# Expert-row gathers that wait for the landing of an earlier gather: three places ahead, and two for the last twelve

**Trace summary.** How to read it: one execution, slowest core, us unless ns; L and a number is a source line. 1 busy time by engine, 2 the same in 40 slices (tenths; PEclk the granted TensorE clock), 3 DMA queues, 4 the chain that set the end, 5 groups by cost and what they waited for, 6 DMA issues and landing times. The chain is left out here.

```text
span 463.2 us, 7466 instructions; the slowest of 8 cores (457.2 to 463.2 us)
## 1 busy us (share of the span) xinstructions
PE 348.4 (75%) x3110; PEld 174.7 (38%) x3110; DVE 193.1 (42%) x449; ACT 140.5 (30%) x276; POOL 93.8 (20%) x79
## 2 busy tenths in 40 slices
PE   1799999899999999999656770057556695799463
PEld 0354347374677555442212330013212271237121
DVE  3400262413322111100201547979999959950003
ACT  1421212112121211120002310179977754542000
POOL 1000000000000000000000288288323314864000
PEclk9999999999999999978665675557865556799857
DMA  8999999999999999999999999999999999999981
GB/s 194 336 341 342 340 340 335 316 339 335 337 346 333 342 339 324 335 342 345 338 329 344 313 325 341 343 340 340 341 333 337 338 337 332 333 337 329 342 292 43
DMA packets 22148, 150.17 MB, mean 324 GB/s; under 512 B 3080, under 2 KB 3496, under 8 KB 4279
## 3 DMA queue, kind: packets, MB, share of 16 engines
q1 hardware_dynamic: 12384, 87.17, 56.1%
q0 software_dynamic: 9360, 62.22, 39.7%
q10 hardware_dynamic: 370, 0.30, 0.3%
HBM read 154.31 MB, written 0.26 MB: 334 GB/s over the span
## 5 line engine op out<-in xcount | busy, mean ns | idle before, releaser
L1642 PE MATMUL bank<-same_row,laid_coefs 128*96 128x512 bf16 (+3 forms) x144 | 52.1, 504 | 35.9 <-DVE same_row L1208 34.0
L1107 DVE CUSTOM_DVE_ANT_0 rows<-rows,x_rep 128x2048 f32<-128x2048 f32 x32 | 73.1, 2290 | 14.0 <-DMA rows<-peer_u,pick_row 14.0
L791 ACT ACTIVATE unread<-same_row 128x2048 uint8<-128x2048 bf16 (+15 forms) x48 | 65.8, 1371 | 30.0 <-DVE same_row L1208 29.4
L593 POOL DMA_INDIRECT rows<-peer_u,pick_row x32 | 46.8, 1463 | 57.2 <-DVE pick_row L1153 46.7
L589 POOL DMA_INDIRECT rows<-peer_v,value_row x31 | 40.9, 1319 | 52.3 <-DVE pre L1107 40.0
L1663 PE MATMUL bank<-rows,row_coef 128*32 128x256 f32 x512 | 38.6, 437 | 11.4 <-DMA rows<-peer_v,value_row 10.6
L1642 PEld LDWEIGHTS bank<-same_row,laid_coefs 128*96 128x96 bf16 x144 | 19.6, 159 | 69.2 <-issue 54.7
L564 POOL TENSOR_TENSOR rms<-rms,mhalf 128x4 f32<-128x4 f32 x1 | 1.0, 1017 | 180.2 <-DVE rms L1045 180.2
L1586 PE MATMUL bank<-laid_ids,ones 128*128 128x512 f32 x16 | 12.3, 942 | 27.9 <-ACT laid_ids L772 27.9
L1489 PE MATMUL bank<-probsT,h 128*128 128x512 f32 (+2 forms) x72 | 31.6, 565 | 0.0
L1605 PE MATMUL bank<-ring,h1T 128*32 128x256 f32 x256 | 23.3, 528 | 9.8 <-DMA ring<-w_query 6.6
(11 more groups left out here) (219 smaller groups left out, 383.2 us busy)
## 6 DMA issues: line engine op xcount, KB each, us to landing
ring<-w_q SPq DMA_DIRECT2D x16, 1024.0 KB, 31.6
ring<-w_v SPq DMA_DIRECT2D x16, 1024.0 KB, 31.2
ring<-w_out SPq DMA_DIRECT2D x16, 1024.0 KB, 17.4
ring<-w_query SPq DMA_DIRECT2D x16, 1024.0 KB, 31.9
ring<-w_k SPq DMA_DIRECT2D x12, 1024.0 KB, 32.9
ring<-w_k_rot SPq DMA_DIRECT2D x4, 1024.0 KB, 21.4
h<-x SPq DMA_DIRECT2D x4, 512.0 KB, 8.2
keysT<-keys_t SPq DMA_DIRECT2D x1, 1024.0 KB, 21.2
```

What stands on the lines that cost most here:

```text
L593: nc.gpsimd.indirect_dma_start(rows[g % ROW_SLOTS][:], None, peer_u, bass.IndirectOffsetOnAxis(pick_row[:, k:k + 1], 0)).then_inc(row_in[g ...
L791: nc.scalar.activation(unread[n % 2][:, 0:(last - first) * P], same_part(j, half, first, last).rearrange("p k q -> p (k q)"), ACT.Copy, ac ...
L1107: nc.vector.tensor_tensor_reduce(u_rows[:], u_rows[:], x_rep[:], 1.0, 0.0, ALU.mult, ALU.add, pre[:, k:k + 1]).then_inc(dotted, 1)
L1642: ins = nc.tensor.matmul(bank[g][0:PARTS * OWN, (lo - g * BUNCH) * P:], laid_coefs[j // BUNCH % len(laid_coefs)][:, j % BUNCH].rearrange(" ...
```

**Timings so far.**

- time, median of 3 runs: 464.84 us (464.83 to 465.23)
- the profiled execution's own time: 465.0 us
- span of its slowest core, core 0: 463.2 us
- spans of the eight cores: 457.2 to 463.2 us
- busy share of the span on core 0: PE 75%, DVE 42%, ACT 30%, POOL 20%
- DMA, mean over the span: 324 GB/s

**Task.**

```python
D_MODEL, SEQ = 2048, 256
PEER_HEADS, PEER_N_KEYS, PEER_TOPK = 8, 128, 16      # 128 * 128 experts

def peer_ffn(h, w_query, sub_keys, expert_u, expert_v):
    q = jnp.einsum('td,de->te', xt, w_query).reshape(T, PEER_HEADS, 2, PEER_KEY_DIM // 2)
    s = jnp.einsum('thcd,hcnd->thcn', q, sub_keys).astype(jnp.float32)
    sv, si = lax.top_k(s, PEER_TOPK)
    ...
    top_s, pos = lax.top_k(cand, PEER_TOPK)
    idx = jnp.take_along_axis(cand_idx, pos, axis=-1)
    g = jax.nn.softmax(top_s, axis=-1)
    ...
        u = expert_u[ib]
        a = gb.astype(xb.dtype) * jax.nn.gelu(jnp.einsum('tkd,td->tk', u, xb), approximate=False)
        return jnp.einsum('tk,tkd->td', a, expert_v[ib])
```

**Modification.** Before a gather is issued, GpSimd waits until the gather three places ahead of it has landed; for the last twelve of the 64, until the one two places ahead has landed. `row_in` of a buffer counts 16 for each gather that has landed in it. Both halves of the last gather are issued after that one wait. Nothing else is changed.

```diff
--- before.py
+++ after.py
@@ -313,6 +313,8 @@
     laid_coefs = [over(f"laid_coefs{i}", [P, BUNCH, PARTS, OWN], (SMALL + 10 * KB, Q_TILES + 8 * KB)[i], BF16)
                   for i in range(2)]
     SPARE = [CAND, PICK_EQ]
+    IN_FLIGHT = 3
+    IN_FLIGHT_LATE, LATE = 2, 12
     unread = [over(f"unread{i}", [P, SPLIT * P], SPARE[i], U8) for i in range(2)]
     summed = [over(f"summed{i}", [PARTS * OWN, BUNCH * P], SPARE[i]) for i in range(2)]
     assert Q_TILES + 8 * KB + 8 * P <= Q_TILES_END and SMALL + 10 * KB + 8 * P <= RING
@@ -572,6 +574,9 @@
                     pool.wait_ge(value_ready, k // BUNCH + 1)
                 if FREE_SLOTS <= g < ROW_SLOTS:
                     wait_used(pool, LAST_TILES + g - FREE_SLOTS)
+                ahead = IN_FLIGHT_LATE if g >= 2 * PICKS - LATE else IN_FLIGHT
+                if g >= ahead:
+                    wait_row(pool, g - ahead)
                 if g >= ROW_SLOTS:
                     last_of_u, last = pick_at(g - ROW_SLOTS)
                     pool.wait_ge(dotted if last_of_u else row_used, last + 1)
```

**Predicted.** The prediction took the DMA engines to bound the kernel in the expert stage. From 464.8 us, -3 us for the end and +1 us for bubbles gave 462.8 us, range 456.5 to 469.

**Outcome.** Slower: a run takes 4.4% more time than it did.

The changed kernel takes 484.8 us (median of 10 runs) against 464.8 us before: slower by 20 us, ratio 1.0435, 95% interval 1.0407 to 1.0462. In a few executions (one of the ten before, at 490.1 us) the cores of one die show a lower granted clock and the time is longer; all ratios here are of the other executions alone, while the medians are of all.

A forecast was written before the change was run, and what follows sets the result against it.

The forecast's parts named there:

- even end: At the last gathers, a short queue holds back engines ahead and feeds the laggard; half of the idle counted, -3 us.
- bubbles with two in flight: In the last twelve gathers, 3.1 us of work against about 2.7 us; 0.1 us charged for each, +1 us.
- three in flight it took as free: Ahead of the last twelve gathers, 6.2 us of work remain against about 2.7 us before new work moves; nothing charged.
- 2.7 us of response: After a landing, 0.99 us of GpSimd descriptors and 1.7 us for a small store pass before new work moves.
- The queued work: In the expert stage a gather brings 128 rows, 1.05 MB, about 3.1 us; three queued give 9.3 us.
- the least distance between issue and landing: Every value gather before was issued at least 14.0 us ahead of landing, so issues held back for a buffer add nothing.
- The way to the other side: In the last twelve gathers engines run dry about 0.5 us each, +6 us, 471 us; slower by over 0.2% had 0.28.
- the ragged end: At the last gathers the engines finish unevenly, with 5.9 us of idle engines up to the last landing.

**Why the prediction was wrong.**

The prediction was 462.8 us, in a range of 456.5 to 469; the kernel takes 484.8 us, 4.35% more. Its sum was -3 us for an even end and +1 us for bubbles with two in flight; three in flight it took as free. Both terms failed, and what three in flight cost was missing.

The gathers are counted from 0: 0 to 31 read `peer_u`, 32 to 63 `peer_v`, and 52 to 63 are the last twelve. A gather has landed when the last of the 16 DMA engines has reported its part; its spread is the time from the first report to the last. Stage times are medians over the eight cores.

**The main cause of the outcome.** The kernel is bound by the DMA engines from the first gather to the last, and for most of the loss the change leaves them less queued work than it takes to notice a landing and to get a new gather moving. From the first gather's issue to the last landing a mean engine was idle for 21.0 us instead of 7.0 us, and busy for 192.3 us instead of 186.8 us with the same bytes. Two in flight for the last twelve gathers cost 9.0 us (34.5 to 43.5 us from the landing of gather 51 to the last landing), three in flight ahead of them 5.9 us between the landings of gathers 31 and 51 and 5.6 us up to gather 31. Those last 5.6 us are mostly slower packets on busy engines, and their cause is open. With the two-places wait for the last twelve alone the kernel was 2.1% slower; with three places for all, 2.8%; with four, 0.45%; with six, nothing (ratio 0.9994, interval 0.9976 to 1.0013).

**The bubble with two in flight: right mechanism, wrong size.** The prediction set 2.7 us of response (0.99 us of GpSimd and 1.7 us of a small store) against 3.1 us of queued work and charged 0.1 us for each of the last twelve. The measured cost is 0.75 us each. The timeline of GpSimd in the changed kernel, on its slowest core, shows the true loop:

```profile
452.39 0.99 POOL L594 DMA_INDIRECT rows<-peer_v,value_row  x1 [4.78 <-DMA rows<-peer_v,value_row]
454.83 0.99 POOL L594 DMA_INDIRECT rows<-peer_v,value_row  x1 [1.46 <-DMA rows<-peer_v,value_row]
460.06 0.99 POOL L594 DMA_INDIRECT rows<-peer_v,value_row  x1 [4.24 <-issue]
462.41 0.99 POOL L594 DMA_INDIRECT rows<-peer_v,value_row  x1 [1.36 <-DMA rows<-peer_v,value_row]
467.43 0.99 POOL L594 DMA_INDIRECT rows<-peer_v,value_row  x1 [4.04 <-DMA rows<-peer_v,value_row]
```

Two gathers are issued 2.4 us apart and the next 5.0 to 5.2 us later: two in 7.5 us, 3.8 us for each. The loop is 0.8 us from a landing to the start of the issue (466.65 to 467.43 us), 1.0 us of issue, and 5.4 us from its end to the landing; even the first of the 16 engines reports its part done 4.2 us after the issue's end (medians over the late gathers of all cores). With two small GpSimd instructions put ahead of each late issue, so that it started 1.35 us behind the landing instead of 0.78 us, the tail took 46.4 us and the kernel 1.0% more: GpSimd's time is part of the loop. By the Trainium skill ("DMA: Bandwidth & Descriptors", section "Anatomy of one DMA — SWDGE (gpsimd) path") such a DMA takes a fixed 2.0 us and its bytes at 436 GB/s, for 0.9 MB an estimate of 4.1 us; the trace, with another gather in flight and eight cores reading, has 5.4 us. The right question would have been how often a whole loop fits, not how long the engines' idle part should be.

The queued work was over-sized too. A gather of `peer_v` was taken as 128 rows, but the kernel sends the index of a repeated expert out of bounds, and such a row isn't fetched. The trace of the kernel before says so (packets, MB and share of the gathers' queue):

```profile
q0 software_dynamic: 9360, 62.22, 39.7%
```

That is 62.22 MB where 64 full gathers are 67.1 MB, so that a gather of `peer_v` is 0.9 MB. At 51.8 us for 20 gathers, one takes 2.6 us, not 3.1 us.

**Three in flight were taken as free: this step failed outright.** They cost 5.6 us from the landing of gather 3, the first that waited, to that of gather 31, and 5.9 us from there to gather 51, by two mechanisms.

In the `peer_u` part the engines run dry only at its start. Gather 3 is issued 0.76 us behind the landing of gather 0 and its issue takes 2.5 us, on every core, where before it took 0.94 us and had been made 5 to 7 us ahead of that landing. Between 272 and 280 us the busy share is 0.71 at the median of the cores, before 1.00, some 2.3 us of idle engines. Behind that it is back at 0.99, but an 8 KB packet takes 404 ns at the mean instead of 381 ns (both in 285 to 340 us), and the bandwidth falls from some 340 to 302 to 323 GB/s. Of the 5.6 us from the landing of gather 3 to that of gather 31, a mean engine was busy for 4.7 us more and idle for 0.6 us more. With three in flight for `peer_u` alone the kernel was 0.91% slower with packets of 397 ns, and with four in flight the packets were back at 381 ns. So this loss goes with a spread of 1.3 us (2.6 us with four in flight, 3.9 us before); why the packets are then slower no run shows.

Behind them, around 392 us, the engines do run dry, because a GpSimd issue there takes three times its usual time. GpSimd and then VectorE in the changed kernel:

```profile
390.87 3.00 POOL L594 DMA_INDIRECT rows<-peer_v,value_row  x1 [2.50 <-DVE pre L1112]
394.14 3.01 POOL L594 DMA_INDIRECT rows<-peer_v,value_row  x1 [0.27 <-issue]
397.42 2.70 POOL L594 DMA_INDIRECT rows<-peer_v,value_row  x1 [0.27 <-issue]
```

```profile
390.72 2.29 DVE L1112 CUSTOM_DVE_ANT_0 rows<-rows,x_rep 128x2048 f32<-128x2048 f32 x1
...
394.00 2.29 DVE L1112 CUSTOM_DVE_ANT_0 rows<-rows,x_rep 128x2048 f32<-128x2048 f32 x1
...
396.97 2.28 DVE L1112 CUSTOM_DVE_ANT_0 rows<-rows,x_rep 128x2048 f32<-128x2048 f32 x1
```

Each slow issue runs beside a dot product and ends 0.9 us after it. This holds on all cores: of 185 issues of the changed kernel that began during a dot product, 183 ended 0.81 to 0.87 us behind its end, after up to 3.0 us, and the 169 without any work of VectorE beside them took 0.93 to 1.16 us. The slow issues at the start of `peer_u`, 2.1 to 2.5 us, are of the same kind. By the Trainium skill ("GPSIMD Engine Reference", section "1. Specifications") GpSimd shares its SBUF interfaces with VectorE and contends with instructions of two SBUF inputs, which this dot product is (`rows` and `x_rep`); the trace agrees, with 2.7 to 3.0 us beside a dot product here and 0.99 us without. The kernel before had the same slow issues, and a window of it shows that they cost nothing there, with GpSimd busy for 9.09 of 10 us and the DMA share at 0.99:

```profile
392.00:402.00 10.00, 7.95 (x59) 2.58 (x57) 9.86 (x15) 5.07 (x8) 9.09 (x4) 0.68 0.99 330
```

A deep queue had hidden them; three gathers don't. The same three gathers in flight in the last twelve, where an issue takes 0.99 us, cost only 1.4 us (35.9 us against 34.5 us). No run took the dot products away, so the share of the 5.9 us that is theirs rests on this contrast. The longest issue of the kernel before, 3,097 ns, stood in the very row that the prediction used for the least distance between issue and landing, 14.0 us. The prediction took the median, 0.99 us, for its reckoning. It is true that 14.0 us is more than the 9.3 us counted for three gathers, but that doesn't make the slow issues free: under the change each must follow the landing that releases it, and nothing is queued any more to cover it.

**The even end gave nothing, where 3 us were counted on.** The premise was that the engines share one bandwidth, so that holding back those ahead feeds the one behind. The end did become even: the last engine was 0.7 us behind the 8th instead of 5.1 us, with three in flight throughout 0.6 us. But no kernel ended earlier: with three in flight throughout the last stretch took 35.9 us, with four 35.3 us, against 34.5 us before (on the chip of the run with four, 34.8 us in a kernel whose last 32 gathers had no wait). The engines ahead were slowed down to the last one, and that one wasn't sped up; why it isn't no run shows, and none made the end even without a short queue.

**The way to the other side** that the prediction named, engines that run dry with two in flight and a time of 471 us, was the right one for half of the loss; its 6 us for the tail measured 9.0 us, though the ragged end that it kept went away, and it had nothing for the 52 gathers ahead of it.

**What to carry to other kernels.**

A limit on transfers in flight must be set against the whole loop, from a landing over the issuing engine's wake-up and issue to the new transfer's own landing, with the longest issue of the trace and not the median: here 7.5 us with two in flight, at 2.6 us for each gather. Three were enough for the last twelve to within 1.4 us; in the stage with VectorE's long instructions four left 0.45% of the kernel's time and six left nothing (five was not run). In a stage that the DMA engines bound, their ragged end is no reserve by itself: first find out whether the last one gets faster when the others wait. An average over a stage hides its first transfers, where a wait leaves the queue empty. A busy share near 1 doesn't prove full speed; read the GB/s beside it.

**What was not expected of the hardware.**

- The DMA engines can be 0.99 busy and still 6% slower: with the gathers' spread (from the first engine's report to the last) at 1.3 us an 8 KB packet took 404 ns at the mean, with a spread of 2.6 us (four in flight) or 3.9 us (no limit) 381 ns.
- A gather's issue on GpSimd took 0.94 to 0.99 us alone in most cases, and one that began during VectorE's dot product of two SBUF operands ended 0.81 to 0.87 us behind it, after up to 3.0 us.
- On two of the eight cores, the slowest among them, the late gathers of the changed kernel fell into pairs, issued 2.3 to 3.0 us apart with 4.1 to 5.8 us between pairs; on the others most of these gaps were 2.7 to 4.3 us. The pairing can't be the main cost: with the wait on the last twelve alone most gaps were 2.7 to 4.5 us, and the tail was as long (44.0 us).
